# Hybrid decoder layer on eight cores: idle TensorE products near the end spaced 3, 3, 2, 2, 1, 2 in place of 3 at each step

## The diff under test

The number of idle products after a step is no longer 3 at each of the steps 56 to 61; it is 3, 3, 2, 2, 1 and 2. That is 13 in place of 18. Nothing else is changed: same instructions, semaphores, buffers and order otherwise.

```diff
     EMBED_AT = (BATCH_STEPS - 2, STEPS - 4)
-    AWAKE_AT = range(STEPS - 8, STEPS - 2)
-    AWAKE = 3
+    AWAKE = {STEPS - 8: 3, STEPS - 7: 3, STEPS - 6: 2, STEPS - 5: 2, STEPS - 4: 1, STEPS - 3: 2}
...
-            def keep_awake():
+            def keep_awake(products):
 
                 pe.wait_ge(zeros_set, 1)
-                for n in range(AWAKE):
+                for n in range(products):
                     pe.matmul(IDLE[:, :], zeros[:, 0:P], zeros, start=True, stop=True)
...
-                if j in AWAKE_AT:
-                    keep_awake()
+                if j in AWAKE:
+                    keep_awake(AWAKE[j])
```

## What the kernel has to compute

```python
x = x + mixed @ w_out[i]
h = rmsnorm(x, g_ffn[i])
x = x + peer_ffn(h, peer_w_query[i], peer_sub_keys[i], peer_u[i], peer_v[i])
gate = jax.nn.sigmoid(rmsnorm(x, g_ple[i]) @ w_ple_gate[i])
x = x + gate * (p[i] @ w_ple_proj[i])
```

## Where the time went without the edit

| what | value |
|---|---|
| median of three runs | 322.67 us (322.45 to 323.51) |
| the profiled execution's own time | 323.83 us |
| its span on the slowest core, core 2 | 322.0 us |
| spans of the other cores | 318.5 to 321.0 us |
| busy on core 2: PE, VectorE, ScalarE, GpSimd | 210.1, 189.2, 78.6, 84.2 us |
| idle products (L1066) | 36 passes, 18.4 us |
| bytes read from HBM by core 2 | 99.87 MB, 311 GB/s over the span |

### One profiled run, no edit

One profiled execution on the slowest core, in us unless ns is written; L12 is line 12 of the kernel. 1 busy time (PEld: TensorE's weight loads), 2 busy tenths in 40 slices (PEclk: granted clock), 3 DMA queues, 4 the chain that ended last, 5 costly groups with the idle time before them and its releaser, 6 DMA issues.

```text
span 322.0 us, 4774 instructions; the slowest of 8 cores (318.5 to 322.0 us)
## 1 busy us (share of the span) xinstructions
PE 210.1 (65%) x1846; PEld 110.5 (34%) x1846; DVE 189.2 (59%) x524; ACT 78.6 (24%) x174; POOL 84.2 (26%) x77
## 2 busy tenths in 40 slices
PE   8999998999997582156406644066744333439995
PEld 3688875788544250011100411012300000003334
DVE  2475894610215909888888577868285546545532
ACT  3474318542113021211121211212510000000033
POOL 0000040500001707068305542033256434300000
PEclk9999999999999998555555765555865555557999
DMA  6999999999998999999999999999999999999910
GB/s 127 317 326 303 317 343 337 334 342 338 336 338 301 332 302 336 343 340 339 347 338 336 342 340 346 311 337 347 328 308 350 312 339 337 337 347 336 324 49 18
DMA packets 16583, 100.45 MB, mean 312 GB/s; under 512 B 2480, under 2 KB 3760, under 8 KB 5040
## 3 DMA queue, kind: packets, MB, share of 16 engines
q0 software_dynamic: 9504, 67.11, 61.8%
q1 hardware_dynamic: 7056, 33.03, 31.3%
HBM read 99.87 MB, written 0.26 MB: 311 GB/s over the span
## 4 chain that ended last, share of the span: by engine, by line
DMA 29%; DVE 20%; PE 14%; issue 4%; ACT 2%; DVEq 0%; POOLq 0%
DMA rows<-uv,idx 21%; DMA w_raw<-uv,idx 8%; PE bank L1066 6%; DVE w_raw L1287 3%; PE bank L1100 3%; PE bank L264 3%; DVE rows L1287 2%; DVE few_hit L1244 2%; ACT gelu L1169 1%; DVE diag L1295 1%; DVE top_i L1223 1%; DVE top_i L1258 1%; DVE rest L1251 1%; DVE top_s L1255 1%; DVE pos L1267 1%
## 5 line engine op out<-in xcount | busy, mean ns | idle before, releaser
L1100 PE MATMUL bank<-w_raw,diag 128*32 128x256 f32 x352 | 42.3, 571 | 79.3 <-DVE diag L1295 79.3
L991 POOL DMA_INDIRECT w_raw<-uv,idx x42 | 47.2, 1124 | 80.5 <-PE bank L1100 60.0
L1287 DVE SCALAR_TENSOR_TENSOR w_raw<-w_raw,h 128x1024 f32<-128x1024 f32 x44 | 53.8, 1223 | 16.8 <-DMA w_raw<-uv,idx 16.4
L1100 PEld LDWEIGHTS bank<-w_raw,diag 128*32 128x32 f32 x352 | 8.5, 131 | 109.9 <-DVE diag L1295 107.1
L1169 ACT ACTIVATE gelu<-dots 128x1 f32<-128x1 f32 x64 | 13.0, 203 | 125.4 <-DVE w_raw L1287 83.3
L1295 DVE TENSOR_SCALAR diag<-fold,gelu,gate 128x32 f32<-128x32 f32 x64 | 24.6, 385 | 26.1 <-ACT gelu L1169 26.0
L1100 PE MATMUL bank<-rows,diag 128*32 128x256 f32 x160 | 19.8, 585 | 17.8 <-DVE diag L1295 17.8
L1287 DVE SCALAR_TENSOR_TENSOR rows<-rows,h 128x1024 f32<-128x1024 f32 x20 | 24.4, 1220 | 10.2 <-DMA rows<-uv,idx 10.2
L991 POOL DMA_INDIRECT rows<-uv,idx x20 | 22.4, 1122 | 19.6 <-PE bank L1100 17.2
L1066 PE MATMUL bank<-few_hit 128*128 128x512 f32 x36 | 18.4, 652 | 0.0
L478 PE MATMUL bank<-w_hi,hT 128*128 128x512 f32 x64 | 17.9, 391 | 0.4 <-ACT w_hi L183 0.4
(11 more groups left out here) (206 smaller groups left out, 322.7 us busy)
## 6 DMA issues: line engine op xcount, KB each, us to landing
w_raw<-wts SPq DMA_DIRECT2D x19, 1024.0 KB, 21.0
over_tokens<-wts SPq DMA_DIRECT2D x4, 1024.0 KB, 18.5
over_hi<-wts SPq DMA_DIRECT2D x2, 1024.0 KB, 17.4
space<-xT_win SPq DMA_DIRECT2D x2, 512.0 KB, 7.3
w_raw<-wts SPq DMA_DIRECT2D x2, 512.0 KB, 9.8
space<-xT_win SPq DMA_DIRECT2D x1, 1024.0 KB, 14.0
kq<-wts SPq DMA_DIRECT2D x1, 1024.0 KB, 12.3
over_lo<-wts SPq DMA_DIRECT2D x1, 1024.0 KB, 22.8
```

What stands on the lines that cost most here:

```text
L991: pool.indirect_dma_start(rows[j % ROWS], None, uv, bass.IndirectOffsetOnAxis(idx[:, j:j + 1], 0))\
L1100: last = pe.matmul(Y[b][quarter(q), 0:QW], diag[j % 4][:, :], rows[j % ROWS][:, at:at + QW], start=first, stop=last_step)
L1287: dve.scalar_tensor_tensor(out=u, in0=u, scalar=1.0, in1=h2[j // BATCH_STEPS][:, :], op0=ALU.mult, op1=ALU.mult, accum_out=dots[:, j:j + 1 ...
```

## On the chip

Change in run time: -1.0%.

Over 20 runs of each the changed kernel takes 318.95 us (median) and the kernel before 322.44 us. The ratio is 0.9895, with a 95% interval from 0.9873 to 0.9917: faster by 1.05%, some 3.4 us. The forecast was 318.7 us, in a range from 317.7 to 320.5.

A forecast was written before the change was run, and what follows sets the result against it. Idle products after steps 56 to 61 were taken to bound TensorE's path: five at 0.923 us give at most 4.6 us, cut to 3.8 by the last half row on core 2; 322.67 - 3.95 = 318.7 us, range 317.7 to 320.5.

The forecast's parts named there:

- Idle products in TensorE's path, 0.923 us each: After steps 56 to 61, idle products stand in the path that sets the end; each costs 0.923 us.
- Five removed could give 4.6 us, less what is late next: Removing five idle products after steps 58 to 61 gives at most 4.6 us; 3.8 us on core 2.
- 3.95: Gain in us subtracted from the median 322.67 us of the kernel before to forecast 318.7 us.
- I take the difference of 3.8 to 4.0 to hold: The whole kernel's median was to gain the same 3.8 to 4.0 us as the profiled execution.
- The last v half is what is late next, released about 0.6 us after the traffic: Ahead of step 63, the last half row binds next on core 2, released at 308.8; gain there 3.8 us.
- The clock holds: TensorE's granted clock stays 1.00 from step 57 to the end with the fewer idle products.
- a fall ahead of step 62: Rival, 7%: the clock falls before step 62 and stays low, making the median 324.9 us, slower.
- The price of a lost clock: In the tail at 1.2 GHz: gate products +3.0, turn +0.2, 0.4 hidden behind the table load; some 2.8 us.
- Where the steps stand: Steps 58 to 61 were to start 2.4 us apart without the embedding, diags still ready ahead of them.
- the second rival: At steps 62 and 63, the last rows limit the gain to 2 to 3 us: 319.7 to 320.7 us; 16%.
- The last rows bind harder: Rival, 16%: slowest core like core 6, or release 1.5 us or more after the last bytes; gain 2 to 3 us.

The follow-up runs named there:

- e0_changed: The changed kernel itself (3, 3, 2, 2, 1, 2 idle products) timed again beside three thinner kernels; ratio to the kernel before 0.9868, median 319.36 us.
- e10_changed: The changed kernel itself timed once more, in another call beside other variants; ratio to the kernel before 0.9879, median 319.22 us.
- e8_one_less: One idle product less than the changed kernel, after step 61 (3, 3, 2, 2, 1, 1); ratio to the kernel before 0.9942, median 321.70 us.
- e1_none: All idle products after steps 56 to 61 left out, against the changed kernel's 13; ratio to the kernel before 0.9960, median 323.11 us.
- e7_no_last: The changed kernel without its two idle products after step 61 (3, 3, 2, 2, 1, 0); ratio to the kernel before 0.9915, median 321.49 us.
- e5_thin: 9 idle products (3, 3, 1, 1, 0, 1) against the changed kernel's 13; ratio to the kernel before 0.9954, median 322.50 us.

## Afterwards

### Why the prediction was right, point by point

- *Idle products in TensorE's path, 0.923 us each.* Right in the mechanism: the chain of after has none, and taking two away or adding two moves the time as the path says. The price is mis-sized. 2.77 / 3 spreads over three products the 0.2 us that a block costs whatever its number; one product taken out of a block gives 0.86 us, so the ceiling is 4.3 us and not 4.6.
- *Five removed could give 4.6 us, less what is late next.* Right in kind. The gain of the runs, 3.4 us, is smaller than the 3.95 on which 318.7 was built. That the time came out only 0.25 us above the forecast is in part luck: the kernel before was also a little faster over 20 runs (322.44) than over three (322.67). Two terms were mis-sized. One is the price above: on core 0, for which I said that all of 4.6 us comes back, step 56 to the end went from 33.1 to 28.9 us, 4.2. The working for core 2 is hardly touched by it, as there the last half row was to bind. The other is "I take the difference of 3.8 to 4.0 to hold" for other executions: the mean over the cores of the two profiles gives 3.6. I took the profiled core's gain for the typical one, and added a little for cores that would near 4.6. But in all three profiles of the changed kernel the slowest core is one that waits for the last half row (core 4 here, core 6 of e0_changed, core 4 of e10_changed), and a core like that gets back less than its share of the fillers. How much of the missing half microsecond falls to each of the two is open.
- *The last v half is what is late next, released about 0.6 us after the traffic.* Right: 0.5 to 0.8 us on core 4, 0.4 to 0.9 over the four cores that wait for it. The Trainium skill puts most of a fixed cost of about 2 us into the receipt for the last byte ("DMA: Bandwidth & Descriptors", the breakdown of the fixed cost). The estimate worked out from that, a release at 309.5 to 310 and so some 1.3 to 2 us behind the traffic, is longer than this trace has it.
- *The clock holds.* Right, on all 24 cores of three profiles, but I put a fall ahead of step 62 at only 7%, on an argument that was weak: products 32 columns wide in the tail hold it, so the thinned stretch would. e8_one_less shows that one product less loses it on two of eight cores. The forecast was right on this point with less margin than I gave it, and that is luck too. Four of the 20 runs lie between 320 and 322 us. One of them (321.63) spent 3.9 us outside the span of its longest core, where the others spend 1.8 to 2.3, so it owes its length to no core. Whether the other three are a core that lost the clock is open: the profile exists for one execution only.
- *The price of a lost clock.* I had 3.0 for the gate products, 0.2 for the turn and 0.4 hidden, 2.8 for the tail; measured 3.4 to 3.5 (11.8 and 11.9 against 8.4). The mis-sized term is the gate products. From the first to the last of them core 4 of e1_none takes 316.99 - 308.84 = 8.15 us, core 2 of before 318.79 - 314.42 = 4.37: 3.8 us more. The mean square between them, which the sum left out, has 0.4 of it (L1057 takes 1.01 us in place of 0.61), and the second wide and the narrow piece together cost 2.1 and not 1.8. The turn was right (0.16 us from it to the first gate product), and so were the 0.4 us hidden behind the table load: 3.8 + 0.2 - 3.5 leaves some 0.4 to 0.5.
- *Where the steps stand, and the second rival.* Steps without the embedding that have two fillers start 2.5 us apart in after (2.4 forecast, again the price). "The last rows bind harder" (16%) is part of what happened, by less than that rival said: it had a gain of 2 to 3 us, and the slowest cores do wait for the last half row, but the release came within 0.9 us.

### What to carry to other kernels

Work that only keeps a clock up is free only as long as it is shorter than the wait it fills; add up its time per step against the pace of what is waited for, and look whether the real work behind it is late for its input. Thin such fillers from the end (early ones hide in waits, late ones stand in the path), and stop where another wait comes last: below that point next to nothing is left to gain and the clock can be lost. Price a filler by what one more of it costs (0.86 us here) and not by the block's time over its number (0.92). On several cores judge by the core whose data comes latest, since one that loses its clock can set the time of all.

### What the runs showed of the hardware that I had not expected

- Without any fillers the clock did come up on its own on six of eight cores ahead of step 62 (0.89 between 303.0 and 305.5 on e1_none's core 4), behind the embedding product, which with the products around it keeps TensorE busy for all 3 us from 300 to 303 at 0.50. It fell again around the turn of x.
- The loss is a matter of the execution and the core: with the same program six cores kept 1.00 and two fell to 0.50 (e8_one_less, e7_no_last), and in e5_thin core 5 kept 1.00 through 303 to 306 with TensorE busy 1.01 of 3 us, while six others lost it. The runs don't show what decides it. One thing stands out in the profiles of e7_no_last and e8_one_less: on three of the four cores that lost the clock the first three fillers, after step 56, had taken only 4.02 to 4.18 us, and on the twelve that kept it 4.66 to 5.48 us. A short first block leaves TensorE with longer waits later. It is no rule: core 3 of e7_no_last lost the clock with 5.01, and core 3 of e5_thin kept it with 3.92.
